# A two-layer diffusion backbone: chunk 0 of the depthwise convolution moves wholly from GpSimd to VectorE

### What does this kernel compute?

```
h = modulate(rmsnorm(x)); u = h @ w_in          # recurrent, gate, values (2 x 512)
# branch 1: 4-tap depthwise conv, gates, linear scans in both directions, times gelu(gate)
# branch 2, the one that matters here:
g = v[..., :512] * sigmoid(v[..., 512:])
g = dwconv(g, dw_w, dw_b, (15, 15))             # 31 taps, 512 channels, all float32
conf = silu(layernorm(g))                       # mean and variance over the 512 channels
x = x + g1 * (concat([lru, conf]) @ w_out)
x = x + g2 * (swiglu(h2) or moe_swiglu(h2))     # then the next layer; last a rmsnorm
```

### What was edited?

DVE does all columns of chunk 0, as it did for its other chunks: 128x512 in layer 0, 128x256 in layer 1, with as many operations as before. POOL's taps, their product buffer and their semaphore go; POOL builds the diagonals as soon as the low parts of the norm before are done. Which operations follow which unit on DVE, and which taps PE has, is not changed.

```diff
--- before.py
+++ after.py
@@ -21,7 +21,7 @@
 NH, DH = 8, 64
 TAPS, PAD = 31, 15
 
-POOL_CHUNK, DVE_CHUNKS, PE_CHUNKS = 0, ((0, 1, 2), (0, 1)), ((3,), (2, 3))
+DVE_CHUNKS, PE_CHUNKS = ((0, 1, 2), (0, 1)), ((3,), (2, 3))
 DIAGS = 4
 DVE_ITEMS = (5, 10)
 PE_TAPS = (3, 8)
@@ -178,7 +178,6 @@
     rc, _, _ = sb("rec_conv", [P, KL, T])
     gg, _, _ = sb("gelu_gate", [P, KL, T])
     yy, _, _ = sb("scan_sum", [P, KL, T])
-    pv, _, _ = sb("pool_product", [P, C], at=h32_at + DIAGS * P * 4)
     rg, _, _ = sb("rec_gate", [P, 2, T])
     ig, _, _ = sb("in_gate", [P, 2, T])
 
@@ -251,7 +250,7 @@
     names = """consts_in params_in x_in bd_in x_out params_t misc_in misc_t misc_ready pos_in x_tr x_ready params_ready silu_ready cols_ready
         memset_done hi_done lo_done row_out mt_mm mod_ready ctx_done scaled table_in mod_step mod_sum0 decay_done decay_exp
         sq_done sum_mm root_done norm_step h32_done hH_done hL_done
-        mm_done gates_done glu_done rec_done gelu_done rconv_done conv_step pool_conv pe_conv diag_done pe_conv_out
+        mm_done gates_done glu_done rec_done gelu_done rconv_done conv_step pe_conv diag_done pe_conv_out
         bd_mm sig_done act_step dve_step ig_done root_in scan_done lru_done ln_mm ln_step
         res_done silu_out g_prod gH_done gL_done fT_done
         router_in logits_mm route_step route_exp pos_mm items_done tok_tr tok_out dest_done slots_zero scattered
@@ -297,16 +296,10 @@
     def win_col(i):
         return WIN_BASE[WIN[i][0]] + WIN[i][1] * UC
 
-    def conv_part(l, c_, t, pool=False):
+    def conv_part(l, c_, t):
 
         if l == 0:
-            if c_ == POOL_CHUNK:
-                s_ = 0 if pool else 1
-                return glu[:, c_, s_, t:t + C], cv[:, c_, s_, :]
             return glu[:, c_, :, t:t + C], cv[:, c_, :, :]
-        if c_ == POOL_CHUNK:
-            a, b = (0, C // 2) if pool else (C // 2, C)
-            return glu[:, c_, 1, t + a:t + b], cv[:, c_, 1, a:b]
         return glu[:, c_, 1, t:t + C], cv[:, c_, 1, :]
 
     def pe_taps(u):
@@ -516,24 +509,6 @@
                 for k in range(KD):
                     low(hL[:, k, cols(full)], hH[:, k, cols(full)], cols(full))
 
-            def conv(l):
-
-                c_ = POOL_CHUNK
-                v_ = pv[:, 0:C if l == 0 else C // 2]
-                pool.wait_ge(sem["hL_done"], counts["low"])
-                pool.wait_ge(sem["glu_done"], KL * l + c_ + 1)
-                pool.wait_ge(sem["pad_zero"], 4 * (l + 1))
-                for t in range(TAPS):
-                    done = l * (2 * TAPS - 1) + 2 * t
-                    g_, o_ = conv_part(l, c_, t, pool=True)
-                    if t == 0:
-                        inc(nc.gpsimd.tensor_scalar(o_, g_, tap(l, t, c_), layer_par(l, R_DWB + c_), ALU.mult, ALU.add), "pool_conv")
-                    else:
-                        pool.wait_ge(sem["pool_conv"], done - 1)
-                        inc(nc.gpsimd.tensor_tensor(v_, g_, tap(l, t, c_).to_broadcast([P, C if l == 0 else C // 2]), ALU.mult), "pool_conv")
-                        pool.wait_ge(sem["pool_conv"], done)
-                        inc(nc.gpsimd.tensor_tensor(o_, o_, v_, ALU.add), "pool_conv")
-
             def diagonals(l):
 
                 for m_, (t, c_) in enumerate(PE_CONV[l]):
@@ -547,7 +522,6 @@
             norm_low(0)
             for l in range(DEPTH):
                 full = side(l, "x")
-                conv(l)
                 diagonals(l)
                 if l == 0:
                     pool.wait_ge(sem["bd_mm"], 4 * KL)
@@ -1065,7 +1039,6 @@
                 n = cols(full)
                 dve.wait_ge(sem["lru_done"], KL * (l + 1))
                 dve.wait_ge(sem["pe_conv"], PE_BASE[l + 1])
-                dve.wait_ge(sem["pool_conv"], (l + 1) * (2 * TAPS - 1))
                 for c_ in PE_CHUNKS[l]:
                     o_ = cv[:, c_, :, :] if full == 0 else cv[:, c_, 1, :]
                     b_ = bank[pe_bank(c_)]
@@ -1426,8 +1398,6 @@
                 conv(l, pe_taps(AT[("wout", l, 0)] - 1)[2], len(PE_CONV[l]))
                 pe.wait_ge(sem["sig_done"], 4 * KL * (l + 1))
                 for c_ in range(KL):
-                    if c_ == POOL_CHUNK:
-                        pe.wait_ge(sem["pool_conv"], (l + 1) * (2 * TAPS - 1))
                     if c_ in DVE_CHUNKS[l]:
                         pe.wait_ge(sem["conv_step"], DVE_BASE[l] + (c_ + 1) * TAPS)
                     else:
```

### What does the profiler show before the change?

One profiled execution on the slowest core, in us unless ns is written; L12 is line 12 of the kernel. 1 busy time (PEld: TensorE's weight loads), 2 busy tenths in 40 slices (PEclk: granted clock), 3 DMA queues, 4 the chain that ended last, 5 costly groups with the idle time before them and its releaser, 6 DMA issues.

```text
span 1874.8 us, 21879 instructions
## 1 busy us (share of the span) xinstructions
PE 1697.6 (91%) x7875; PEld 1381.4 (74%) x7875; DVE 1408.3 (75%) x1436; ACT 1040.5 (56%) x917; POOL 250.9 (13%) x317
## 2 busy tenths in 40 slices
PE   5778996799999999778787999999999999999993
PEld 5566664578888888566586888888888888888883
DVE  5789984665645656668547898989898989898985
ACT  5434673222122222347437777777777878787873
POOL 1284132021001010283510000000000000000000
PEclk8889997899999999789878999999999999999997
DMA  9333342446445555121048999999999999999995
GB/s 318 123 109 123 113 137 65 135 127 188 136 146 167 180 180 186 62 90 45 1 180 331 366 404 359 397 355 407 353 404 358 405 351 402 356 403 353 410 346 210
DMA packets 213271, 458.50 MB, mean 245 GB/s; under 512 B 9184, under 2 KB 125920, under 8 KB 213216
## 3 DMA queue, kind: packets, MB, share of 16 engines
q1 hardware_dynamic: 209888, 449.37, 66.6%
q0 software_dynamic: 1664, 5.24, 0.8%
q10 hardware_dynamic: 1664, 3.16, 0.5%
HBM read 441.49 MB, written 16.25 MB: 244 GB/s over the span
## 4 chain that ended last, share of the span: by engine, by line
issue 49%; PE 34%; DVE 9%; POOL 3%; ACT 3%; DMA 1%; SPq 0%; POOLq 0%; DVEq 0%; ACTq 0%
PE bank L1384 26%; PE bank L1410 2%; DVE conv_out L1020 2%; PE bank L1374 2%; PE bank L1485 1%; DVE w_lo L911 1%; DVE h L1005 1%; DMA raw<-in_w_mod 1%; POOL conv_out L535 1%; PE bank L1397 1%; POOL pool_product L533 1%; POOL tap_diags L544 1%; DVE rstd L971 1%; PE bank L1475 1%; ACT w_hi L586 1%
## 5 line engine op out<-in xcount | busy, mean ns | idle before, releaser
L586 ACT ACTIVATE w_hi<-raw 128x2048 fp32r<-128x2048 f32 (+1 forms) x399 | 727.4, 1833 | 387.7 <-PE bank L1384 221.0
L1249 DVE TENSOR_TENSOR w_lo<-raw,w_hi 128x2048 fp32r<-128x2048 f32 (+1 forms) x317 | 678.7, 2167 | 101.1 <-ACT w_hi L586 101.0
L1384 PE MATMUL bank<-h_hi,w_hi 128*128 128x512 f32 (+1 forms) x736 | 293.4, 399 | 59.1 <-POOL h_lo L512 43.9
L911 DVE TENSOR_TENSOR w_lo<-raw,w_hi 128x2048 fp32r<-128x2048 f32 (+1 forms) x82 | 188.6, 2300 | 133.8 <-ACT w_hi L586 133.8
L1384 PE MATMUL bank<-h_hi,w_lo 128*128 128x512 f32 (+1 forms) x736 | 280.5, 381 | 0.0
L1384 PE MATMUL bank<-h_lo,w_hi 128*128 128x512 f32 (+1 forms) x736 | 280.2, 381 | 0.0
L1618 PE MATMUL bank<-w_hi,xe_hi 128*128 128x512 f32 x864 | 256.1, 378 | 1.5 <-DVE xe_lo L1281 1.5
L1618 PE MATMUL bank<-w_hi,xe_lo 128*128 128x512 f32 x864 | 253.3, 375 | 0.0
L1618 PE MATMUL bank<-w_lo,xe_hi 128*128 128x512 f32 x864 | 252.6, 374 | 0.0
L1384 PEld LDWEIGHTS bank<-h_hi,w_hi 128*128 128x128 f32 x736 | 146.8, 199 | 96.1 <-issue 41.8
L1618 PEld LDWEIGHTS bank<-w_lo,xe_hi 128*128 128x128 f32 x864 | 152.6, 189 | 29.7
(11 more groups left out here) (207 smaller groups left out, 1994.9 us busy)
## 6 DMA issues: line engine op xcount, KB each, us to landing
raw<-in_moe_w SPq DMA_DIRECT2D x250, 1024.0 KB, 7.9
raw<-in_moe_w SPq DMA_DIRECT2D x72, 768.0 KB, 5.6
raw<-in_w_mod SPq DMA_DIRECT2D x48, 1024.0 KB, 5.6
raw<-in_ffn_w SPq DMA_DIRECT2D x30, 1024.0 KB, 5.4
raw<-in_w_in SPq DMA_DIRECT2D x16, 1024.0 KB, 5.5
raw<-in_w_out SPq DMA_DIRECT2D x8, 1024.0 KB, 5.2
x_by_slot<-zeros SPq DMA_DIRECT2D x12, 512.0 KB, 6.8
xe_rows<-x_by_slot SPq DMA_DIRECT2D x10, 512.0 KB, 8.5
```

The costliest lines, as they stand in the source:

```text
L586: return nc.scalar.activation(dst, src, ACT.Copy, scale=scale)
L911: inc(V.tensor_tensor(wl[s][:, 0:n], raw[s][:, 0:n], wh[s][:, 0:n].bitcast(F32), ALU.subtract), "lo_done")
L1249: inc(V.tensor_tensor(wl[s][:, 0:n], raw[i % NR][:, 0:n], wh[s][:, 0:n].bitcast(F32), ALU.subtract), "e_lo")
L1384: last = mm(dst, l_[:, w_], r_[:, k, sel], start=(n == 0), stop=(n == 3 * k_n - 1))
```

### What were the times without the change?

| | before |
|---|---|
| time, median of 3 runs | 1876.28 us (1875.99 to 1878.88) |
| profiled execution, time | 1876.63 us |
| profiled execution, span | 1874.8 us |
| busy PE / DVE / ACT / POOL | 1697.6 / 1408.3 / 1040.5 / 250.9 us |
| mean granted PE clock | 0.946 of full speed |

### What was expected?

The prediction took VectorE's chain to bound layer 0, and GpSimd's taps and diagonals behind them the chain in layer 1, with gaps in VectorE: 1876.3 - 8.5 - 3 = about 1865 us, range 1858 to 1870.

### What happened to the run time?

Run time went down by 0.97%.

The changed kernel takes 1858.16 us (median of four, 1856.44 to 1861.59) against 1876.13 us for the kernel before: ratio 0.9903, 95% interval 0.9886 to 0.9921, so 18.0 us less. The profiled execution took 1861.59 us, the longest of its four, with a span of 1859.7 us; the traces therefore show 15.1 us of the gain.

What follows compares the result with a forecast made beforehand.

Steps and rivals of the forecast that it cites:

- the mechanism of the forecast: Layer 0, about 105 to 190 us: waits run through VectorE, whose operations are stretched while GpSimd runs its own taps.
- Doubled columns are roughly free: VectorE, chunk 0: five taps of 256 columns beside GpSimd's taps take 4.20 us, five of 512 without them 3.89.
- the size of the surcharge in layer 0: VectorE in layer 0: decay series, low parts, taps and recurrent convolution without the stretching sum to 9.9 us saved.
- The decay series: VectorE in layer 0: the second series took 9.2 us against 4.7 for the first, saving 4.5 us.
- the six low parts: VectorE in layer 0: six low parts at 0.40 us each save 2.4 us.
- the taps were counted at 0.7 us: VectorE in layer 0: five batches at 0.3 us save 1.5; the last batch, already unstretched at 3.11, costs 0.8.
- The eight operations of the recurrent convolution: VectorE in layer 0: 8.3 us here, 5.9 without GpSimd late in layer 1, saving 2.3 us.
- Taking off 1.4 us: Layer 0: of the sum of 9.9 us only 8.5 is counted, since TensorE becomes the limit in places.
- 2.4 us for the early diagonals of layer 1: TensorE in layer 1 waited at most 2.4 us for the first diagonals; they come earlier, saving 2.4 us.
- The 0.6 us for unstretched operations in layer 1: VectorE in layer 1: unstretched low part and recurrent operations bring diagonals about 0.6 us earlier, 3 us in all.
- The path to slower: Stretching isn't GpSimd's doing; doubled columns cost 31 x 0.25 us in layer 0, 31 x 0.17 in layer 1: 1889 us; slower 0.03.

### Why the sign and the mechanism of the forecast were right, and its size was not

The forecast was 1865 us, 11.3 us less; measured were 1858.16 us, 18.0 us less (15 to 21 by the interval of the ratio), at the lower edge of the range of 1858 to 1870.

**The main cause.** Each operation of VectorE cost a surcharge while GpSimd ran its own taps of the convolution, and in layer 0 VectorE's chain set the pace. With GpSimd quiet, five taps of 512 columns take 3.90 us, less than five of 256 columns took beside it (4.20). Where GpSimd was given the same taps back in layer 0, as spare work that nobody reads, the kernel took 1878.45 us instead of 1858.16, and the taps of layer 0 took 186.2 us instead of 166.8. The forecast named this mechanism, and the runs bear it out.

**Doubled columns are roughly free.** This holds for both effects together, not for the columns alone. They cost 6.7 us on the chain of layer 0: with the context half of chunk 0 left undone that stretch took 160.1 us instead of 166.8. The quiet pays 16.6 us (160.1 against 176.7 before, at the same widths). The difference is the 9.9 us gained there.

**The step that failed first: the size of the surcharge in layer 0, the recurrent convolution above all.** The forecast added up 9.9 us for VectorE there. The trace has 11.2: the first low part behind GpSimd's last tap came 58.7 us behind the second gated product, and the same low part now comes 47.5 us behind it. The decay series (4.7 us instead of 9.2) and the six low parts (about 0.4 us less each) were counted about right; the taps were counted at 0.7 us and saved 1.0. The eight operations of the recurrent convolution took 8.3 us and were expected to take 5.9, which they took late in layer 1, taken to be "without POOL". But there GpSimd was building diagonals beside them. Its row and that of six of the eight operations before the change, and then these six in layer 0 of the changed kernel:

```profile
858.24 7.11 POOL L544 TENSOR_TENSOR tap_diags<-shape_consts,params_t 128x128 f32<-128x128 f32 x8 [14.10 <-PE bank L1410]
861.79 4.77 DVE L1036 SCALAR_TENSOR_TENSOR rec_conv<-rec_pad,params_t,rec_conv 128x512 f32<-128x512 f32 x6
```

```profile
132.34 4.06 DVE L1010 SCALAR_TENSOR_TENSOR rec_conv<-rec_pad,params_t,rec_conv 128x512 f32<-128x512 f32 x6
```

With GpSimd quiet all eight took 5.1 us, so this term is worth 3.2 us and not 2.3.

**Taking off 1.4 us because TensorE becomes the limit in places: it did, and the amount is in part luck.** From 131.5 to 151.6 us TensorE was busy 19.98 of 20.10 us and the chain of waits ran through it and then through ScalarE. VectorE, which had not waited there before, then stood 0.88 us for ScalarE. Of the 11.2 us, 9.86 were left at the end of the stretch, 1.35 less; about 1.0 of them went at this wait and about 0.4 in the doubled taps behind it. So layer 0 gained 9.9 us and not 8.5 (10.3 with layer 0 alone changed, where the time was 1865.73 us, 11.0 less). That the sum of 9.9 with nothing taken off would have hit it is chance.

**The second term that was too small: 2.4 us for the early diagonals of layer 1.** That was the longest wait of TensorE for the first diagonals, and it is gone. But the sixteen products behind it also took 4.65 us instead of 5.89, and from the third gated product to the low part behind them VectorE needed 23.0 us instead of 26.3, which is 3.3 us. The five traces in which the diagonals are early all have 23.0 us there. Where GpSimd runs all its taps of layer 1 first, it is 26.3 us before the change, 28.7 with layer 0 alone changed, and 29.6 with all the taps given back as spare work.

**The 0.6 us for unstretched operations in layer 1: not seen.** With 18 of 31 taps given back to GpSimd as spare work and the diagonals in time, VectorE's operations were stretched again (ten taps took 5.53 us instead of 5.17), but it had to wait for ScalarE behind them in either case, and its next low part started 41.4 us into the stretch with and without them.

**What stays open.** The 9.9 us of layer 0 and the 3.3 us of the early diagonals make 13.2 of the 18.0 us; the other 4.8 were not found. 1.1 us of them are traced in the mixer of layer 1, which gained 4.4 us: 0.4 ahead of the third gated product and 0.8 behind the last scan, less 0.1 between. But these two parts took 41.9 to 44.0 us and 53.7 to 55.9 us in the four traces in which GpSimd has no taps in layer 1 at all. The two traced stretches give 14.2 us, and the medians 18.0. With layer 1 alone changed the median fell by 7.5 us and the traced stretch by 3.9. The profiled execution of each of these two kernels was 3.4 us over its median, so about this much lies outside what the traces show. The stretches that the change doesn't touch scatter over the eight traces too: from the last scan of layer 0 to the norm of layer 1 they took 504.8 to 508.6 us, and the experts to the end 911.3 to 915.9. Nor do the spare taps in layer 1 add up: with all of them and with 18 of them the median was 11.7 and 5.4 us over the changed kernel, and the traced stretch only 7.8 and 2.2.

**The path to slower** (the stretching isn't GpSimd's doing, 1889 us) was refuted directly: the small decay-rate step took 0.17 us with GpSimd quiet and 0.47 or 0.60 us beside its spare taps.

### What carries over to other kernels?

Before work is given to GpSimd to relieve VectorE, compare the same VectorE operation in the trace beside a busy and beside a quiet GpSimd, and charge the difference to every operation of VectorE in that stretch, not only to those of the shared task. Where GpSimd also feeds another engine, look at what stands behind the shared work in its program order. Before a row is taken for the price "without GpSimd", look at everything that GpSimd does beside it, not only at the shared task. And when an engine is expected to become the next limit, do not go by its idle time in the whole stretch: TensorE had 11 of 56 us idle before the change and 5.7 after it, and still set the pace for 20 us in the middle. What it takes off the gain is read from the chain of waits there.

### What did the runs show of the hardware?

The surcharge is nearly one amount per operation, whatever its width: 0.33 us for a tap of 256 columns (4.20 against 2.57 us for five), 0.30 us for one of 512 (5.41 against 3.90), 0.30 to 0.43 us for a step of only 8 columns (0.47 and 0.60 against 0.17), 0.4 us for an operation of the recurrent convolution, of 512 columns (8.3 against 5.1 us for eight), and 0.4 to 0.5 us for a low part of 2048 columns. Building diagonals on GpSimd does it as well: beside it the eight took 5.9 us. So narrow operations suffer most, and an operation that doubles its width pays no second surcharge. The timelines of the kernel before show why, first DVE's small steps and then GpSimd's taps in the same two microseconds (start, duration):

```profile
110.48 0.47 DVE L941 TENSOR_SCALAR decay_rate<-decay_rate 128x8 f32<-128x8 f32 x1
110.98 0.17 DVE L940 TENSOR_TENSOR decay_rate<-decay_rate 128x8 f32<-128x8 f32 x1
111.19 0.60 DVE L941 TENSOR_SCALAR decay_rate<-decay_rate 128x8 f32<-128x8 f32 x1
```

```profile
110.29 0.64 POOL L533 TENSOR_TENSOR pool_product<-glu_pad,params_t 128x256 f32<-128x256 f32 x1
111.00 0.76 POOL L535 TENSOR_TENSOR conv_out<-conv_out,pool_product 128x256 f32<-128x256 f32 x1
```

The step that starts at 110.48 ends at 110.95, just after GpSimd's product (110.93); the one from 111.19 ends at 111.79, just after GpSimd's sum (111.76). The small product behind each step starts just ahead of the next operation of GpSimd (110.98 against 111.00) and keeps its 0.17 us. DVE waits for the rest of one operation of GpSimd, not for a share of its own work. It goes the other way too: the tap sum of GpSimd that began at 121.93 us, beside a low part of DVE from 121.31 to 124.00, took 2.65 us instead of 0.76.

The Trainium skill, "SBUF — State Buffer", Who interferes with whom, calls the ports that VectorE and GpSimd share an exclusive lock, held for a whole instruction. The rows above agree with it: what VectorE loses is 0.3 to 0.5 us each time, about half of an operation of GpSimd or somewhat more (0.64 and 0.76 us), at 8 columns as at 512.
